# Stick-breaking attention: the scan's column of ones moves from PSUM to SBUF, and score chunks rotate over four banks

**Profile.** How to read it: one execution, slowest core, us unless ns; L and a number is a source line. 1 busy time by engine, 2 the same in 40 slices (tenths; PEclk the granted TensorE clock), 3 DMA queues, 4 the chain that set the end, 5 groups by cost and what they waited for, 6 DMA issues and landing times.

```text
span 2334.0 us, 47451 instructions; the slowest of 8 cores (2328.2 to 2334.0 us)
## 1 busy us (share of the span) xinstructions
PE 2204.7 (94%) x15612; PEld 1265.3 (54%) x15612; DVE 1528.7 (65%) x1643; ACT 1166.3 (50%) x2155; POOL 1019.5 (44%) x761
## 2 busy tenths in 40 slices
PE   3699999999999999999899999998999899999997
PEld 1246744444764445666466666443566566666543
DVE  1877523567652456555689988688555599899745
ACT  2634312233431234776666666354667667666521
POOL 2510133110013212444588788422354488788700
PEclk8799999999999999999999999999999999999999
DMA  9556344856643583341576777964242278678853
GB/s 184 124 111 141 74 72 106 252 134 119 149 91 55 128 261 80 64 80 42 89 128 117 128 130 117 216 229 138 76 82 51 55 131 137 116 124 129 166 179 145
DMA packets 355259, 288.77 MB, mean 124 GB/s; under 512 B 290128, under 2 KB 306752, under 8 KB 355024
## 3 DMA queue, kind: packets, MB, share of 16 engines
q1 hardware_dynamic: 333408, 207.34, 36.0%
q0 software_dynamic: 21616, 78.39, 21.5%
HBM read 242.31 MB, written 50.33 MB: 125 GB/s over the span
## 4 chain that ended last, share of the span: by engine, by line
PE 79%; DVE 6%; issue 5%; DMA 5%; ACT 2%; POOL 1%; DVEq 0%; SPq 0%; ACTq 0%; POOLq 0%
PE bank L968 28%; PE bank L1140 15%; PE bank L1407 11%; PE bank L1456 5%; PE bank L1393 5%; PE bank L1065 5%; PE bank L1439 4%; PE bank L1232 2%; DMA arena<-arena 1%; DMA wr<-pool_waT 1%; DMA arena<-xs_scratch 1%; DVE sg L2129 1%; DVE arena L1894 1%; DVE arena L2207 1%; DVE yT L2216 1%
## 5 line engine op out<-in xcount | busy, mean ns | idle before, releaser
L2207 DVE TENSOR_TENSOR_SCAN arena<-arena,bank 128x2048 f32<-128x2048 f32 (+15 forms) x256 | 603.1, 2404 | 80.4 <-ACT arena L1800 80.4
L968 PE MATMUL bank<-hT,wr 128*128 128x512 bf16 x2560 | 576.6, 380 | 10.4 <-DVE sg L2129 6.2
L832 POOL TENSOR_TENSOR arena<-arena 128x2176 bf16<-128x2176 f32 x128 | 487.8, 3811 | 147.7 <-DVE arena L2207 143.5
L1800 ACT ACTIVATE arena<-bank 128x512 f32<-128x512 f32 (+3 forms) x640 | 337.2, 538 | 211.0 <-PE bank L1439 152.8
L968 PEld LDWEIGHTS bank<-hT,wr 128*128 128x128 bf16 x2560 | 247.3, 98 | 304.1 <-issue 20.8
L1407 PE MATMUL bank<-hT,wr 128*128 128x512 bf16 x1536 | 391.0, 380 | 2.9 <-ACT tt L1830 2.4
L1140 PE MATMUL bank<-yT,ow 128*128 128x512 bf16 x1024 | 231.8, 379 | 0.0
L1439 PE MATMUL bank<-arena 128*128 128x512 bf16 (+3 forms) x640 | 218.4, 348 | 11.4 <-ACT arena L1800 11.1
L1407 PEld LDWEIGHTS bank<-hT,wr 128*128 128x128 bf16 x1536 | 144.5, 98 | 156.0 <-issue 6.8
L1140 PE MATMUL bank<-arena,wr 128*128 128x512 bf16 x896 | 206.4, 379 | 0.0
L2011 DVE SCALAR_TENSOR_TENSOR arena<-bank,abT,arena 128x512 f32<-128x512 f32 x120 | 88.5, 748 | 126.3 <-PE bank L1140 126.2
(11 more groups left out here) (187 smaller groups left out, 3153.6 us busy)
## 6 DMA issues: line engine op xcount, KB each, us to landing
wr<-odd_in_w POOLq DMA_DIRECT2D x56, 512.0 KB, 8.1
arena<-xs_scratch SPq DMA_DIRECT2D x55, 512.0 KB, 7.1
arena<-x SPq DMA_DIRECT2D x48, 512.0 KB, 9.0
wr<-even_in_w POOLq DMA_DIRECT2D x32, 512.0 KB, 9.9
y_scratch<-yT SPq DMA_DIRECT2D x64, 256.0 KB, 3.3
xs_scratch<-arena SPq DMA_DIRECT2D x32, 512.0 KB, 3.8
arena<-y_scratch SPq DMA_DIRECT2D x28, 512.0 KB, 8.3
out<-arena SPq DMA_DIRECT2D x28, 512.0 KB, 2.7
```

The lines of the kernel that those rows point to most:

```text
L832: e.tensor_tensor(self.w[m % 3], self.P[m % NP][:, 1:PW + 1], self.P[m % NP][:, 0:PW], op=ALU.subtract).then_inc(s.q_w, 1)
L968: mm = e.matmul(pb[:, :], w[:, kc, :], self.hT[:, kc, tg * 512:(tg + 1) * 512], start=(kc == 0), stop=(kc == 7))
L1800: e.activation(self.P[m % NP][:, base + k0:base + k0 + w], banks[G % 3][:, 0:w], AF.Sigmoid, scale=-QS).then_inc(s.a_g, 1)
L2207: e.tensor_tensor_scan(row, row, bass.AP(one.tensor, one.offset, [[512, 128], [0, hi - lo]]), 1.0, op0=ALU.mult, op1=ALU.mult).then_inc(s. ...
```

**Starting point.**

| what | value |
|---|---|
| time, median of 3 runs | 2338.67 us (2335.94 to 2544.19) |
| the profiled execution, its own time | 2335.51 us |
| its span, slowest core (all cores) | 2334.0 us (2328.2 to 2334.0) |
| TensorE busy in the span | 2204.7 us, 94% |
| VectorE busy | 1528.7 us, 65% |
| ScalarE busy | 1166.3 us, 50% |
| GpSimd busy | 1019.5 us, 44% |
| granted TensorE clock, all cores | 0.983 to 0.989 |
| first and last scan of attention start at | 1134.3 us, 2208.1 us |

**Task.**

```python
def stick_breaking(q, k, v):                      # S = 2048, 8 heads of 128, blocks of 128 queries
    for i in range(S // SB_QBLOCK):
        q0, q1 = i * SB_QBLOCK, (i + 1) * SB_QBLOCK
        z = jnp.einsum('bthd,bshd->bhts', q[:, q0:q1], k[:, :q1]).astype(jnp.float32) * scale
        strict = np.arange(q1)[None, :] < np.arange(q0, q1)[:, None]
        log_beta = jax.nn.log_sigmoid(z)
        log_1m = jnp.where(strict, jax.nn.log_sigmoid(-z), 0.0)
        after = lax.cumsum(log_1m, axis=3, reverse=True) - log_1m
        w = jnp.where(strict, jnp.exp(log_beta + after), 0.0)
        outs.append(jnp.einsum('bhts,bshd->bthd', w.astype(v.dtype), v[:, :q1]))
```

**Change tried.** The column of ones is a tensor of its own in SBUF, written once at the start of the first attention stage, in place of a column of bank 7 written in each stage. Score chunk G goes to bank 0, 1, 2 or 7 by G mod 4, in place of bank G mod 3, so TensorE's wait for the sigmoid of an earlier chunk goes back four chunks in place of three. The first chunk of a stage that goes to bank 7 waits for the last GLA product, which reads that bank.

```diff
+Z_BANKS = (0, 1, 2, 7)
...
+        self.one = sb("one", [128, 1], F32)
...
             G = NCP * m + c
-            pb = banks[G % 3]
-            if G >= 3:
-                e.wait_ge(s.a_g, G - 2)
+            pb = banks[Z_BANKS[G % 4]]
+            if G >= 4:
+                e.wait_ge(s.a_g, G - 3)
+            if m % 64 == 0 and c == 3:
+                e.wait_ge(s.d_ot, 32 * (b + 1))
...
-            e.activation(self.P[m % NP][:, base + k0:base + k0 + w], banks[G % 3][:, 0:w], AF.Sigmoid, scale=-QS
+            e.activation(self.P[m % NP][:, base + k0:base + k0 + w], banks[Z_BANKS[G % 4]][:, 0:w], AF.Sigmoid, scale=-QS
                          ).then_inc(s.a_g, 1)
...
     def dve_sb(self, e, b):
         s, banks = self.s, self.banks
-        one = banks[7][:, 0:1]
-        e.wait_ge(s.d_ot, 32 * (b + 1))
-        e.memset(one, 1.0).then_inc(s.d_one, 1)
+        one = self.one[:, 0:1]
+        if b == 0:
+            e.memset(one, 1.0).then_inc(s.d_one, 1)
...
                 e.wait_ge(s.a_g, need)
-                if m == 64 * b:
-                    e.wait_ge(s.d_one, b + 1)
-                e.tensor_tensor_scan(row, row, bass.AP(one.tensor, one.offset, [[512, 128], [0, hi - lo]]), 1.0, op0=ALU.mult,
+                if m == 0:
+                    e.wait_ge(s.d_one, 1)
+                e.tensor_tensor_scan(row, row, bass.AP(one.tensor, one.offset, [list(one.ap[0]), [0, hi - lo]]), 1.0, op0=ALU.mult,
                                      op1=ALU.mult).then_inc(s.d_P, 1)
```

**Predicted.** Scans and GpSimd's tensor_tensors in sequence were to bound the kernel, 9.15 us a pair against TensorE's 5.58: 2338.7 + 457 + 26 is about 2822 us. Predicted 2820 us, 8 times in 10 between 2700 and 2930.

**Outcome.** The edit cost 17.4% of the run time.

| | before | after |
|---|---|---|
| time, median of 4 runs | 2337.31 us | 2743.18 us |
| ratio of after to before, with its 95% interval | | 1.1739 [1.1723, 1.1756] |
| profiled span, slowest core | 2334.0 us | 2739.2 us |
| TensorE busy | 2204.7 us, 94% | 2258.4 us, 82% |
| VectorE busy | 1528.7 us, 65% | 2005.7 us, 73% |

The changed kernel is 17.4% slower. The profiled span grew by 405 us.

The account below looks back on a forecast made before the run.

Parts of the forecast that it names:

- TensorE sets the pace before, and the fourth bank has little to remove: Attention stages: TensorE busy 99.45 of 100 us; the fourth bank can remove 11.4 us of waiting, at most 0.5%.
- A scan with two SBUF operands waits for the whole GpSimd operation: VectorE's scans: one beside a 1.14 us GpSimd tensor_tensor took 2.17 us, usually 1283 ns, held throughout, not slowed in part.
- A column repeated with step zero counts as an SBUF input: VectorE's scans: the column in SBUF was taken as a second SBUF operand; no size of its own.
- The rival: VectorE's scans: the step-zero column may not be read as a stream, nothing held up, 2334 us; chance within 2%: 0.10.
- Three score buffers keep the sequence full: Attention stages: the three score buffers give enough slack to keep scans and GpSimd operations in unbroken sequence; no size given.
- The sum: Per pair of query blocks: 4.71 us scan, 3.81 subtraction, half a 1.26 us gate product, together 9.15 us against TensorE's 5.58.
- handing over: Between VectorE's scans and GpSimd's operations: about 0.2 us a pair of query blocks, 26 us more in all.
- The clock: TensorE, with 40% idle time, could lose its full clock, making the time more than forecast; no size given.

**Why the prediction was right in mechanism, and what its sum mis-sized.**

**The main cause.** VectorE's scan, once both its operands are in SBUF, can't run beside a GpSimd operation that reads SBUF. The scans' recorded time went from 603.1 to 1081.0 us, and the 478 us more are waiting for GpSimd. With only the column of ones moved and the banks left as before, the kernel took 1.1747 times [1.1663, 1.183] the time before, as with the whole change (1.1739); with GpSimd's subtraction replaced by a fill of the same tile, which reads nothing, the changed kernel was back at 1.004 [0.9987, 1.0093]. These two runs show cause and condition; both GpSimd operations that collided read two SBUF operands, and one that reads a single one was not tried.

**TensorE sets the pace before, and the fourth bank has little to remove.** This held: TensorE was busy 99.45 of 100 us, and waited 11.4 us in all for ScalarE before score matmuls. No run gave the fourth bank to a kernel with the column in PSUM: all eight banks are in use there. What it brings alone was therefore not tried; the 11.4 us are what it had to remove, in all of the span. In the changed kernel it cut that wait from 68.1 us (three banks) to 48.6 us, with no difference in the time that the intervals could tell. Nearest to its worth alone comes the run with fills, at about the old pace and with four banks: the wait is 6.5 to 7.4 us on its eight cores, and 10.1 to 11.4 in the kernel before, so some 4 us, 0.2% (an estimate, as GpSimd's work differs too).

**A scan with two SBUF operands waits for the whole GpSimd operation.** As a mechanism this held, with the length a little overstated. It was read off a single pair of instructions of the first layer, a scan of 2.17 us in place of 1.28 that began beside a GpSimd tensor_tensor of 1.14 us; that row already has 0.89 us lost, not 1.14, a difference that the prediction passed over. In the changed kernel scans of 384, 512 and 896 columns each gained the same 3.57 us, so it is a wait and not a slower rate. The Trainium skill, "SBUF — State Buffer", section "Who interferes with whom", says that a VectorE instruction with two SBUF inputs contends with a GpSimd instruction that reads SBUF, but not with one that only writes it. The traces here agree on both halves: subtractions of 3.81 us took 5.86 in the mean, and 128 fills of 1.91 us were held by nothing.

**A column repeated with step zero counts as an SBUF input.** The rival, that one element per partition is not read as a stream and holds nothing up, fell: with that operand in SBUF the kernel lost 17%, with it in PSUM nothing was held (54 subtractions took 3802 to 3825 ns beside scans).

**Three score buffers keep the sequence full.** This held: in the stage VectorE was busy, with its waits for GpSimd, in 99.46 of 100 us.

**The sum.** For each pair of query blocks the bound moved from TensorE (5.58 us) to VectorE and GpSimd in sequence, as forecast, but the sequence was put at 9.15 us and 0.2 us for handing over, and it measured 8.84 us by the starts of the subtractions. The term that was too large is what the operations of GpSimd cost a scan. They went in with their full lengths, 3.81 us of subtraction and half of 1.26 us of gate product (GpSimd's other operation in the stage, one for two pairs), 4.44 us a pair; the scans gained 478 / 128 = 3.73 us. A subtraction holds a scan for 3.57 us, and for less where it began while VectorE still emptied a bank of attention output (2.8 us, 29 of 126); a gate product holds one for 1.00 us (scans of 1280 columns took 3820 ns in place of 2817). There is no extra for handing over. On the other side the sum left out these bank evacuations of VectorE, 40.5 us in all, 0.32 us a pair. Counted at VectorE, which had no gap left: 1081.0 / 128 = 8.45 us of scans with their waits, and 0.32 us, are 8.77 us. The growth checks: the scans gained 478 us, and VectorE had (5.58 - 4.71 - 0.32) x 128 = 70 us free before, which leaves 408 us; the span grew by 405. The time was forecast at 2820 us and measured at 2743, a loss of 406 us where 483 were forecast. The miss would have been larger without a bit of luck: 0.91 us a pair too much (4.44 - 3.73 for holding, 0.20 for handing over) was partly made up by the 0.32 us that was left out.

**The clock.** The prediction allowed for a lost clock on TensorE. In a stretch of 100 us of the stage, with TensorE busy in 71.03 us, the granted clock did fall from 1.00, the level of 2.4 GHz, to a mean of 0.84, between that level and the one of 1.2 GHz, and seventeen values matmuls behind a gap of 10.05 us took 1.97 us where they took 1.12 before. By VectorE's rows it wasn't what set the time: VectorE was busy in 99.46 of 100 us of that stretch, and in both stages its evacuations waited for TensorE's values for 0.4 us in all. No run changed the clock alone.

**What to carry to other kernels.**

Before moving a constant operand of a VectorE instruction from PSUM to SBUF, count its SBUF inputs: with a second one the scans here excluded GpSimd's reading operations, and two engines that ran side by side add up. Per unit of work, add VectorE's work (here 4.71 us of scans and 0.32 of evacuations) to the GpSimd operations that read SBUF (3.81 us of subtraction and 0.63 of gate product), and compare the sum with the pace of the engine that bounds the kernel (5.58 us). The sum is on the safe side, since the holds are a little shorter than the operations: it is 9.47 us here, and 8.84 were measured. With the subtraction cut to 128 of 2176 columns it is 6.06 us, and 1.8% were lost; with the fill, which leaves only the gate product, 5.66 us, and less than 1%. An idle bank is worth at most the wait in front of its user, here 11.4 us of 2334; read that row before paying for the bank.

**What the runs showed of the hardware that was not expected.**

- A held instruction counts as busy in the profile. GpSimd's subtraction of 128 columns, 0.39 us alone, is recorded with up to 3.77 us, and VectorE's busy time rose by 477 us with no work added. A mean that depends on the neighbours, where the minimum doesn't, is the sign.
- The hold is shorter than the holder by nearly the same time, whatever its length: 3.57 us of a subtraction of 3.81 us, 1.00 us of a gate product of 1.27 us, and 0.15 us of the subtraction of 128 columns of 0.40 us (scans of 896 columns took 2148 ns in place of 1994), so 0.24 to 0.27 us less. Whether the holder frees the way before its record ends, or the scan does some of its own work while it is held, was not measured.
- The one that starts second waits. In the changed kernel 38 scans had begun when a subtraction started; they kept their length within 0.03 us, and the subtraction behind them was recorded with up to 7.76 us in place of 3.81.
- From SBUF and from PSUM the column costs the scan the same when it runs freely: 1408 columns took 3059 and 3063 ns.
